# Modulation tiles requested a fixed number of tiles ahead of their use in a four-layer diffusion step

**Trace summary.** One profiled execution on the slowest core, in us unless ns is written; L12 is line 12 of the kernel. 1 busy time (PEld: TensorE's weight loads), 2 busy tenths in 40 slices (PEclk: granted clock), 3 DMA queues, 4 the chain that ended last, 5 costly groups with the idle time before them and its releaser, 6 DMA issues. The chain is left out here.

```text
span 5430.2 us, 137928 instructions
## 1 busy us (share of the span) xinstructions
PE 4834.4 (89%) x60616; PEld 4491.7 (83%) x60616; DVE 2990.6 (55%) x6521; ACT 1598.2 (29%) x3262; POOL 660.2 (12%) x1169
## 2 busy tenths in 40 slices
PE   7779999799988989998968897999897999979999
PEld 5768888799987779997967786999887888869998
DVE  6656665466743656763225544667553666645444
ACT  1223232321123552112324333311232333324112
POOL 0034332000000000000012320000001443410000
PEclk8889999899998999999979998999998999989999
DMA  5510000234313014331321112343122000011221
GB/s 190 177 51 16 27 25 9 91 113 140 134 52 71 2 67 138 131 131 58 124 74 48 47 32 81 115 140 130 55 102 72 23 18 27 16 60 71 78 72 49
DMA packets 146162, 415.01 MB, mean 76 GB/s; under 512 B 23277, under 2 KB 47213, under 8 KB 121136
## 3 DMA queue, kind: packets, MB, share of 16 engines
q1 hardware_dynamic: 134074, 380.42, 21.1%
q10 hardware_dynamic: 11520, 26.22, 1.2%
HBM read 361.88 MB, written 39.44 MB: 74 GB/s over the span
## 5 line engine op out<-in xcount | busy, mean ns | idle before, releaser
L686 PE MATMUL bank<-src_hi,ring_hi 128*128 128x320 f32 x2560 | 813.6, 318 | 78.2 <-DVE src_lo L916 41.2
L686 PE MATMUL bank<-src_lo,ring_hi 128*128 128x320 f32 x2560 | 798.2, 312 | 0.0
L686 PE MATMUL bank<-src_hi,ring_lo 128*128 128x320 f32 x2560 | 798.0, 312 | 0.0
L686 PE MATMUL bank<-hidden_hi,ring_hi 128*128 128x320 f32 x2048 | 644.5, 315 | 54.0 <-DVE hidden_lo L966 36.7
L686 PE MATMUL bank<-hidden_lo,ring_hi 128*128 128x320 f32 x2048 | 640.6, 313 | 0.0
L686 PE MATMUL bank<-hidden_hi,ring_lo 128*128 128x320 f32 x2048 | 638.0, 312 | 0.0
L686 PEld LDWEIGHTS bank<-src_hi,ring_hi 128*128 128x128 f32 x2560 | 487.7, 191 | 97.8 <-DVE src_lo L916 43.3
L686 PEld LDWEIGHTS bank<-src_lo,ring_hi 128*128 128x128 f32 x2560 | 488.4, 191 | 0.0
L686 PEld LDWEIGHTS bank<-src_hi,ring_lo 128*128 128x128 f32 x2560 | 487.5, 190 | 0.0
L686 PEld LDWEIGHTS bank<-hidden_hi,ring_hi 128*128 128x128 f32 x2048 | 392.5, 192 | 64.9 <-DVE hidden_lo L966 38.3
L342 PE MATMUL bank<-src_hi,ring_hi 128*128 128x320 f32 x1472 | 343.9, 315 | 72.7 <-DVE ring_lo L323 41.1
(11 more groups left out here) (433 smaller groups left out, 9630.9 us busy)
## 6 DMA issues: line engine op xcount, KB each, us to landing
ring<-w_mlp SPq DMA_DIRECT2D x128, 1024.0 KB, 4.8
mod_tile<-w_mod_next SPq DMA_DIRECT2D x288, 256.0 KB, 4.2
ring<-rw_wrkv SPq DMA_DIRECT2D x22, 1024.0 KB, 5.0
mod_tile<-w_mod SPq DMA_DIRECT2D x32, 512.0 KB, 5.0
rkv<-stage ACTq DMA_DIRECT2D x48, 320.0 KB, 2.5
ring<-dn_win SPq DMA_DIRECT2D x15, 1024.0 KB, 5.1
r_k<-rkv SPq DMA_DIRECT2D x32, 320.0 KB, 3.6
dn_proj<-stage ACTq DMA_DIRECT2D x32, 320.0 KB, 2.2
```

The lines of the kernel that those rows point to most:

```text
L686: last = nc.tensor.matmul(acc[v % 4][:, 0:HALF], wt[:, slot, k, m * P:(m + 1) * P], src[h][k], start=(k == 0 and q == 0), stop=(k == NB - ...
```

**Old kernel.**

| what | value |
|---|---|
| time, median of 3 runs | 5444.75 us (5436.73 to 5444.85) |
| profiled execution, its own time | 5432.03 us |
| its span in the profile | 5430.2 us |
| TensorE matmul busy | 4834.4 us (89%) |
| VectorE busy | 2990.6 us (55%) |
| ScalarE busy | 1598.2 us (29%) |
| mean granted clock of TensorE | 0.945 of full speed |
| HBM traffic | 74 GB/s over the span |
| tile loads of the MLP phases | 288 of 256 KB, 4.2 us to landing (median) |
| slab loads of the MLP phases | 128 of 1024 KB, 4.8 us to landing (median) |

**Reference program.**

```python
def modulation(cond, w_mod, b_mod):
    m = jax.nn.silu(cond) @ w_mod + b_mod
    return jnp.split(m[..., None, :], N_MOD, axis=-1)

def deepnorm_residual(x, delta, gate, g, b):
    return layer_norm(DEEPNORM_ALPHA * x + gate * delta, g, b)

def squared_relu_mlp(h, w_fc1, w_fc2):
    return jnp.square(jax.nn.relu(h @ w_fc1)) @ w_fc2

# the start of rwkv7_mixer
    xr, xw, xk, xv, xa, xg = [h + xx * mu_mix[i] for i in range(6)]
    r = xr @ w_rkv[0]
    k = xk @ w_rkv[1]
    v = xv @ w_rkv[2]
```

**Patch.** In both phases a tile is now requested when the tile that had its buffer has been used, in the place of the queue that belongs to the used tile, not to the requested one. The first tiles are requested ahead of the loop. In the MLP phase the two buffers stay; in the three projections there are four, and the places of the tiles among the twelve slabs change: none is left in the slabs ahead of a new source (the third and seventh, counted from zero).

```diff
@@ sublayer_tail, SyncE
+                def load_tile(t):
+                    sp.dma_start(tile[:, t % 2, :], g.d["w_mod_next"][layer * MOD_TILES + t]).then_inc(s["tile_loaded"][t % 2], 16)
+
                 def load_tiles(i, n):
                     for t in mod_tiles(i, n):
-                        if t == MOD_TILES // 2:
-                            sp.wait_ge(s["tile_used"], t)
+                        sp.wait_ge(s["tile_used"], t + 1)
+                        if t == MOD_TILES // 2 - 1:
                             load_rows(1)
-                        if t >= 2:
-                            sp.wait_ge(s["tile_used"], t - 1)
-                        sp.dma_start(tile[:, t % 2, :], g.d["w_mod_next"][layer * MOD_TILES + t]).then_inc(s["tile_loaded"][t % 2], 16)
+                        if t + 2 < MOD_TILES:
+                            load_tile(t + 2)
 
                 for n in range(OUT_SLABS):
                     next_slab(w, 0, n, n + OUT_SLABS - 1)
                 if nxt is not None:
                     load_rows(0)
+                    load_tile(0)
+                    load_tile(1)
@@ three_projections
-    BY_SLAB = (1, 1, 3, 2, 4, 4, 4, 2, 4, 4, 3, 0)
+    BY_SLAB, TILE_BUFS = (1, 1, 4, 0, 4, 4, 4, 0, 5, 5, 4, 0), 4
...
-            tile, silu, product = sb("mod_tile", 2, D), sb("silu_rows", 2, D), sb("mod_product", D)
+            tile, silu, product = sb("mod_tile", TILE_BUFS, D), sb("silu_rows", 2, D), sb("mod_product", D)
...
+                def load_tile(t):
+                    sp.dma_start(tile[:, t % TILE_BUFS, :], g.d["w_mod_0"][t]).then_inc(s["tile_loaded"][t % TILE_BUFS], 16)
+
                 def load_tiles(n):
                     for t in range(sum(BY_SLAB[:n]), sum(BY_SLAB[:n + 1])):
-                        if t >= 2:
-                            sp.wait_ge(s["tile_used"], t - 1)
-                        sp.dma_start(tile[:, t % 2, :], g.d["w_mod_0"][t]).then_inc(s["tile_loaded"][t % 2], 16)
+                        sp.wait_ge(s["tile_used"], t + 1)
+                        if t + TILE_BUFS < TILES:
+                            load_tile(t + TILE_BUFS)
...
                 ring.load(sp, 0, 0, 1)
                 ring.load(sp, 0, 0, 2)
+                if late_mods:
+                    for t in range(TILE_BUFS):
+                        load_tile(t)
```

More of the change, by code:

```diff
@@ L1189, in three_projections @@
     FIRST_COL, TILES = 2 * NB, 4 * NB
-    BY_SLAB = (1, 1, 3, 2, 4, 4, 4, 2, 4, 4, 3, 0)
+    BY_SLAB, TILE_BUFS = (1, 1, 4, 0, 4, 4, 4, 0, 5, 5, 4, 0), 4
     N_SLABS, PER_SOURCE = SOURCES * SLABS, 2 * SLABS
-    names = SPLIT_SEMS + ["stored:2", "mixed", "mixed_k", "mixed_v", "turn", "block_free", "row_loaded", "tile_loaded:2",
+    names = SPLIT_SEMS + ["stored:2", "mixed", "mixed_k", "mixed_v", "turn", "block_free", "row_loaded", f"tile_loaded:{TILE_BUFS}",
                           "tile_used", "mod_added"]
@@ L1301, in column @@
                 def column(t):
-                    dve.wait_ge(s["tile_loaded"][t % 2], 16 * (t // 2 + 1))
+                    dve.wait_ge(s["tile_loaded"][t % TILE_BUFS], 16 * (t // TILE_BUFS + 1))
                     if t == 0:
@@ L1308, in column @@
                     for c in range(2):
-                        last = nc.vector.scalar_tensor_tensor(tile[:, t % 2, :] if c else product[:, :], tile[:, t % 2, :], 1.0, silu[:, c, :], ALU.mult, ALU.mult,
+                        last = nc.vector.scalar_tensor_tensor(tile[:, t % TILE_BUFS, :] if c else product[:, :], tile[:, t % TILE_BUFS, :],
+                                                              1.0, silu[:, c, :], ALU.mult, ALU.mult,
                                                               accum_out=g.mods[:, n, c:c + 1])
```

**Predicted.** The prediction took TensorE as the bound in all three places touched, fed late by VectorE waiting for tiles. 84 us from the MLP layers plus 27 us from the projections gave 111 us: 5334 us, 8 times in 10 between 5308 and 5385.

**Outcome.** Run time went down by 2.6%.

The changed kernel takes 5295.13 us (median of 4 runs, 5292.39 to 5300.28) against 5440.74 us before (median of 4, 5434.65 to 5444.85): ratio 0.9738, 95% interval 0.9725 to 0.9750, so 145.6 us faster. The profiled execution took 5296.19 us with a span of 5294.4 us, 135.8 us less than the span before.

The account below looks back on a forecast made before the run.

Parts of the forecast that it names:

- A layer without tiles shows what the tiles cost the others: MLP relu evictions: layer 3, without tiles, takes 394.6 us; tiles cost layers 0 and 2 31.4 and 32.7 us.
- The new wait on a tile's use delays no slab: MLP queue: a slab's own condition, the split of an earlier slab, comes after those tile products on VectorE anyway.
- VectorE, held up, holds up TensorE at both changes of the projections' source: First three projections: TensorE stands still because the new source's split comes behind waiting tile products; 29.6 us idle.
- I leave 4 us a layer for that: 84 us come back of 96.: MLP layers 0 to 2: later tiles, asked for one product ahead, may still queue behind the slab; 4 us a layer kept back.
- Layer 1 was estimated at 32 us: MLP of layer 1, evictions not shown: tiles taken to cost 32 us, part of 96 us for three layers.
- 27 us of idle time in the projections, with the clock as reserve: First three projections: four buffers and new tile places remove 27 of 29.6 idle us; the clock's return not counted.
- The stated way to the other side: MLP: third tile waits behind slab, early tiles delay ScalarE's slabs; each layer loses some 6 us more; chance of slower 0.02.

**Why the prediction was right in kind and too small.**

The main cause of the gain is the order of requests in one DMA queue: a slab, and the tiles of its place. Before, the first tiles that VectorE needs after a slab was split were requested right behind the next slab of 1 MB. At one slab of the MLP the tile's product started 6.5 us after the tile's request, which itself had stood behind the slab's; requested ahead of the slab, tiles land in 2.7 us (median), mostly while VectorE does other work. Turning round only this order, with the old waits and the old two buffers, brought each MLP phase from 426 to 431 us down to 394 to 395 us, and the kernel took 5291.49 us. In the three projections the new order alone, with the old places and two buffers, brought 30.7 of 33.0 us. The Trainium skill, "DMA: Bandwidth & Descriptors", section "Queues, rings and completion order", says that each DMA engine takes the descriptors of a ring in order; the 6.5 us behind the slab agree. The Trainium skill, "DMA: Bandwidth & Descriptors", section "Anatomy of one DMA", fits one DMA that GpSimd issues with 2.0 us and its bytes at 436 GB/s; for 256 KB that is an estimate of 2.6 us. The 2.7 us here, of loads that SyncE issues, lie close to it.

Right, step by step:

- *A layer without tiles shows what the tiles cost the others.* The MLP of layer 3 takes 394.6 us; layers 0 to 2 took 426.0, 430.6 and 427.3 us and now take 394.6, 394.3 and 394.6 us. The difference to layer 3 was the gain, to the microsecond. It was a better measure than VectorE's 339.8 us of waiting for tiles, three times what TensorE lost.
- *The new wait on a tile's use delays no slab.* ScalarE's waits for the MLP slabs fell from 134.2 to 7.9 us. Even slabs requested 4 to 9 us later (layer 2) do no harm: with the tiles ahead of the slab in each place and the old waits, ScalarE waited 356.8 us for slabs and the kernel took 5291.49 us.
- *VectorE, held up, holds up TensorE at both changes of the projections' source.* With the tiles there in time, both standstills are gone: TensorE is busy for all of the ten microseconds from 140 and from 220 us, where it was busy 3.58 us and not at all.

Wrong were three sizes, together 22.4 us (133.4 us from the traces, 111 us forecast):

- *"I leave 4 us a layer for that: 84 us come back of 96."* This is the main step that failed: 12 us kept back, where the runs show none. It took for granted that a later tile queued behind the slab costs TensorE time. It costs VectorE time, and VectorE has room: it is busy 298.9 of 395 us in an MLP phase. In the changed kernel its waits for tiles came to 6.4 us a layer. With each tile requested only one ahead they came to 52 us a layer (155.1 us in three), no layer became longer, and the kernel took 5299.61 us. In the kernel before they came to 113 us a layer, more than the 96 us (395 - 298.9) that VectorE is not busy. The room is seen to shrink: VectorE's waits for TensorE and for ScalarE's relu in layer 2 were 70.6 us after the change, 24.2 us with one tile ahead and 3.1 us before. So no residue had to be kept back. That only the sum of the waits counts, and not at which product of a slab they fall, is argued; no run separates the two.
- *Layer 1 was estimated at 32 us*; it lost 36.3 us: 4.3 us.
- *27 us of idle time in the projections, with the clock as reserve.* The idle time gave back 27.0 us (207.00 - 176.57 before, 174.00 - 170.55 after, from the start of the projections at 84 us), but the clock gave 6.0 us more: TensorE is now busy 170.55 instead of 176.57 us for the same matmuls, at a granted clock of 0.99 instead of 0.92. The time at the low clock belonged in the sum.

With these three sizes right the sum would have given 5311 us (5444.75 - 133.4), still 16 us above the 5295.13 us measured. Of these, 4.0 us are the starting time (median 5444.75 us of three runs, 5440.74 us of four), 9.8 us lie between the profiled executions and the medians of their kernels, and 2.4 us lie outside the three places. The kernel before took between 5423.61 and 5446.19 us in its runs, so all but the 2.4 us is scatter; the lower end of the range, 5308 us, lay only 3 us below 5311 us.

The stated way to the other side, about 5460 us if the third tile waits as long as the first did and early tiles hold up the slabs, did not come about: neither wait reached TensorE. In the projections the prediction credited the wrong parts of the change, four buffers and the new places of the tiles. The new places are worth nothing measurable: with the old places and four buffers the kernel took 5292.06 us. The two extra buffers are worth 2.3 us at most: with the old places and two buffers it took 5297.98 us. The 27 us of idle time came back all the same, because the new order of the requests removed them; more buffers with the old order were not run.

**What to carry to other kernels.**

Where a large prefetch and a small transfer that is needed next share a queue, request the small one first if the large one has slack. Here slabs asked for 4 to 9 us later cost nothing, while the tiles behind them held up VectorE. To size such a change, look for a stage of the same kernel that runs without the waiting work and take the difference. The waits of an engine off the critical path overstate it: here 339.8 us of them had cost 100.4 us, and 155.1 us cost nothing.

**What the runs showed of the hardware.**

The clock's share was larger than expected. After a standstill TensorE at first runs at the lower of its two clocks. In the kernel before, after the standstill from 143.6 to 150.5 us (start, duration, two matmuls in each line):

```profile
150.55 0.88 PE L342 MATMUL bank<-src_hi,ring_hi 128*128 128x320 f32 x2 [6.98 <-DVE src_lo L1298]
151.22 0.74 PE L342 MATMUL bank<-src_lo,ring_hi 128*128 128x320 f32 x2
151.76 0.74 PE L342 MATMUL bank<-src_hi,ring_lo 128*128 128x320 f32 x2
...
153.89 0.46 PE L342 MATMUL bank<-src_hi,ring_hi 128*128 128x320 f32 x2
154.18 0.45 PE L342 MATMUL bank<-src_lo,ring_hi 128*128 128x320 f32 x2
```

Two matmuls start every 0.53 us, then every 0.29 us; the granted clock of that slice is 0.81, and it is 0.50 in the slice in which TensorE does nothing. The Trainium skill, "TensorE: Matmul & The Clock Gate", Part 1, tells of a gate with the two levels 1.2 and 2.4 GHz that follows how busy TensorE has been; the granted clock of 0.50 in the standstill and of 1.00 in the same slices after the change agree. The same is seen in the MLP of layer 2, before and after (stretch, length, then busy us of TensorE, its weight loads, VectorE, ScalarE and GpSimd, granted clock, DMA share, GB/s):

```profile
3418.00:3846.00 428.00, 403.31 (x2724) 399.93 (x2724) 296.63 (x701) 91.74 (x126) 0.61 (x3) 0.97 0.38 129
```

```profile
3316.00:3711.00 395.00, 393.09 (x2721) 391.49 (x2722) 298.93 (x701) 91.69 (x125) 0.61 (x3) 1.00 0.43 139
```

Of the 33 us between them 22.8 are idle time of TensorE and 10.2 are matmuls that no longer run at the lower clock: the standstills cost almost half as much again in slow matmuls.

The scatter of the runs has a place, too: from the last relu of layer 1 to the first of layer 2, where no variant differs, the profiled executions took between 960.2 us (the changed kernel with the old places of the tiles in the projections) and 972.0 us (with tiles requested one ahead in the MLP phases). The difference is time of the matmuls: TensorE is busy 822.57 and 834.57 us there, at a granted clock of 0.92 and 0.90. What made the clock differ was not tried.
